# A decoder layer's mixing part with its work planned by due times, memory attention in the attention stream, and the gated conv moved behind it

## The edit

- The planner keeps a clock (`now`), moved on by an estimated cost of each TensorE piece. Work behind a matmul group is registered with a delay (`later`) and enters the list when that time is reached.
- Memory attention units (32) become steps of the same stream as the 288 attention steps: they use the scores' and the accumulator's banks and stand behind a group of attention steps.
- One filler list for all pairs replaces four, with one rate, 1.9, for all steps, 1.4 times that on the first step of a group. Memory keys and values stand between tiles of pair 1; the conv starts once memory attention is done, and its parts 1 to 3 follow pair 3's projections.
- The first scores of a group wait for its own tiles of the pair, not for the pair's last tile.
- The conv's normalised result is written into `mixT` directly, without a store and a load; the memory result goes by way of `mix`, as the attention heads' does; the loads of `mixT` are issued in one go behind the last conv matmuls.
- The accumulator is emptied by one VectorE product for all four parts in place of two and two smaller ones.

The functions `phase`, `fill0` to `fill3`, `heads_turned`, `mem_att` and `mem_q` shown above are gone. The core of the diff:

```diff
-RATE = (2.45, 2.45, 1.7, 1.6)
-GAP = -1.0
+RATE = 1.9
+FIRST = 1.4
...
+    def later(self, dt, what, bank=False):
+        self.waiting.append((self.now + dt, self.no, bank, what))
+        self.no += 1
...
+    def pe(self, cost, *tok):
+        self.put(*tok)
+        self.now += cost
+        self.flush()
+
+    def force(self):
+
+        e = min(e for e in self.waiting if self.free or not e[2])
+        self.now = max(self.now, e[0])
+        self.run(e)
...
-        self.put("hn0", n, b)
-        self.give(b, "tmp", n)
-        self.put("hn1", n)
-        self.put("hn2", n)
-        self.put("hn3", n)
-
-    def turned(self):
-        if self.turn is not None:
-            b, was = self.take()
-            self.put("qT", self.turn, b, was)
-            self.give(b, "QT", self.turn)
-            self.turn = None
-            yield 4 * T128
+        q = self.chains % 2
+        prev, self.slot_user[q] = self.slot_user[q], n
+        self.chains += 1
+        assert prev is None or ("hn3", prev) in self.put_at
+
+        def gained():
+            self.put("hnv", n, b, q, prev)
+            self.give(b, "tmp", n)
+
+        def turned():
+            b2, was2 = self.take()
+            self.pe(4 * T128, "qT", n, b2, was2, q)
+
+            def copied():
+                self.put("QTc", n, b2)
+                self.give(b2, "QT", n)
+
+            self.later(0.3, copied)
+
+        self.put("hn0", n, b, q, prev)
+        self.later(1.3, gained)
+        self.later(3.3, lambda: self.put("hn2", n, q))
+        self.later(5.3, lambda: self.put("hn3", n, q, prev))
+        self.later(7.6, turned, True)
...
-        self.put("vx", n, b)
-        self.give(b, "vx", n)
...
+        def copied():
+            self.put("vx", n, b)
+            self.give(b, "vx", n)
+
+        self.later(0.1, copied)
+        self.made = n
...
+    def unit_ready(self):
+
+        if self.units == 32:
+            return False
+        tg, u = self.units // 8, self.units % 8
+        n = 64 + 4 * tg + 3
+        if self.put_at.get(("QTc", n), 1e9) + 1.5 > self.now:
+            return False
+        return u > 0 or tg == 0 or self.put_at.get(("mc", tg - 1), 1e9) + 4.0 < self.now
+
+    def mem_norm(self, tg):
+        def turned(hm):
             b, was = self.take()
-            self.put("mt", tg, hm, b, was)
-            self.give(b, "mixm", (tg, hm))
-            yield 4 * T128
-
-    def mem_q(self):
+            self.pe(4 * T128, "mt", tg, hm, b, was)
+
+            def copied():
+                self.put("mc", tg, hm, b)
+                self.give(b, "mixm", (tg, hm))
+
+            self.later(0.3, copied)
+
+        for n in range(4):
+            self.later(2.0 + 1.1 * n, lambda n=n: self.put("mq", tg, n))
+            self.later(8.6 + 1.0 * n, lambda n=n: self.put("mb", tg, n))
+            self.later(13.0 + 1.3 * n, lambda n=n: turned(n), True)
+        self.later(7.0, lambda: self.put("mr", tg))
+        if tg == 3:
+            self.later(21.0, self.conv_may)
+
+    def conv_may(self):
+        self.conv_from = self.now
...
+    def conv_fin(self):
+        while ("cr", 3) not in self.put_at:
+            yield None
+        for n in range(16):
+            self.later(2.2 * n, lambda n=n: self.put("cl", n))
+            self.later(2.2 * n + 4.5, lambda n=n: self.put("cf", n))
+
+
+    def fill(self):
+        tile, w = self.tile, self.weights
+        p = [self.tile(1, t, 0, 2) for t in range(16)]
+        for t in range(3):
+            yield from p[t]
+        yield from self.mem_rows(0)
+        for t in range(3, 6):
+            yield from p[t]
+        yield from self.mem_rows(1)
+        yield from p[6]
+        yield from self.mem_k()
+        for t in range(7, 10):
+            yield from p[t]
+        yield from self.mem_v()
+        for t in range(10, 13):
+            yield from p[t]
+        for i in range(4):
+            yield from self.head(64 + i, 3)
+            if i < 3:
+                yield from p[13 + i]
+        w(1.0, 12, 0, 16, ("qkp", 31))
+        w(1.0, 13, 1, 16, ("qkp", 31))
+        w(1.0, 14, 2, 16, ("vp", 31))
+        for i in range(4):
+            yield from self.head(68 + i, 3)
+        while ("s", 1) not in self.put_at:
+            yield None
+        p = [self.tile(2, t, 0, 2) for t in range(16)]
+        for t in range(8):
+            yield from p[t]
+        for tg in (2, 3):
+            for i in range(4):
+                while self.units < 8 * (tg - 1):
+                    if p:
+                        yield from p.pop(0)
+                    else:
+                        yield None
+                yield from self.head(64 + 4 * tg + i, 3)
+                if p:
+                    yield from p.pop(0)
+        w(1.0, 0, 3, 16, ("qkp", 79))
+        w(1.0, 4, 4, 16, ("qkp", 79))
+        for t in p:
+            yield from t
+        w(1.0, 15, 0, 16, ("qkp", 47))
+        w(1.0, 16, 1, 16, ("qkp", 47))
+        w(1.0, 17, 2, 16, ("vp", 47))
+        while self.conv_from is None and ("s", 2) not in self.put_at:
+            yield None
+        p = [self.tile(3, t, 0, 2) for t in range(16)]
+        while self.conv_from is None:
+            yield from p.pop(0)
+        yield from self.conv(0, 3, 4)
+        w(1.0, 1, 3, 16, ("cp", (0, 3, 1)))
+        while ("s", 2) not in self.put_at:
+            yield None
+        for t in p:
+            yield from t
+        w(1.0, 2, 0, 16, ("qkp", 63))
+        w(1.0, 3, 1, 16, ("qkp", 63))
+        self.later(10.0, lambda: self.put("wo29"))
+        yield from self.conv(1, 3, 4)
+        w(1.0, 5, 3, 16, ("cp", (1, 3, 1)))
+        w(1.0, 26, 4, 8, ("cp", (1, 3, 2)))
+        yield from self.conv(2, 0, 3)
+        w(1.0, 30, 0, 8, ("cp", (2, 3, 1)))
+        yield from self.conv(3, 1, 3)
+        w(1.0, 27, 1, 8, ("cp", (3, 3, 1)))
+        w(1.0, 31, 3, 8, ("cp", (3, 3, 2)))
+        self.later(1.0, lambda: self.put("mixl"))
+        yield from self.conv_fin()
...
+    def stream(self):
+        for hp in range(4):
+            for hh in range(2):
+                for g in range(8):
+                    for s in range(g + 1):
+                        yield "a", hp, hh, g, s
+                    for _ in range(4):
+                        if self.unit_ready():
+                            self.units += 1
+                            yield "m", (self.units - 1) // 8, (self.units - 1) % 8
+
+    def scores(self, d):
+        j = len(self.steps)
+        self.steps.append(d)
+        first = d[0] == "m" or d[4] == 0
+        if first:
+            self.before[j] = self.group_end
+        if d[0] == "m" or d[4] == d[3]:
+            self.group_end = j
+        if d[0] == "a":
+            _, hp, hh, g, s = d
+            if (hh, g, s) == (0, 0, 0):
+                self.put("s", hp)
+                if hp == 3:
+                    self.later(2.0, lambda: self.put("wo"))
+            self.last_of[hp] = j
+            while ("QTc", 16 * hp + 2 * g + 1) not in self.put_at or ("vx", 16 * hp + 2 * g + 1) not in self.put_at:
+                if self.made >= 16 * hp + 2 * g + 1:
+                    self.force()
+                else:
+                    next(self.filling)
+        self.pe(0.45 if d[0] == "a" else 0.23, "sc", j)
+        self.put("p", j)
...
+        self.later(4.6, lambda: self.put("en", hp, hh, gp))
+        self.later(6.6, lambda: self.put("ev", hp, hh, gp))
+        self.later(9.2, turned, True)
...
-    def heads_turned(self, every=False):
...
-    def phase(self, att, fill, rate):
...
-    def fill0(self):
...
-    def fill1(self):
...
-    def fill2(self):
...
-    def fill3(self):
...
-        self.phase(self.attn(0), self.fill0(), RATE[0])
-        self.phase(self.attn(1), self.fill1(), RATE[1])
-        self.phase(self.attn(2), self.fill2(), RATE[2])
-        self.phase(self.attn(3), self.fill3(), RATE[3])
-        self.heads_turned(True)
-        self.put("wolast")
...
+        stream, credit, done = self.stream(), 0.0, False
+        self.scores(next(stream))
+        j = 0
+        while True:
+            nxt = next(stream, None)
+            if nxt is not None:
+                self.scores(nxt)
+            self.put("mask", j)
+            credit = min(credit + RATE * (FIRST if j in self.before else 1.0), 3 * RATE)
+            while credit > 0 and not done:
+                c = next(self.filling, 0)
+                done = c == 0
+                if c is None:
+                    break
+                credit -= c
+            self.pe(0.46 if self.steps[j][0] == "a" else 0.23, "pv", j)
+            self.heads(j)
+            j += 1
+            if nxt is None:
+                break
+        while self.waiting or not done:
+            if not done:
+                c = next(self.filling, 0)
+                done = c == 0
+            if self.waiting and (done or c is None):
+                self.force()
         return self.out
...
-                elif kind == "s":
-                    hp, i = a
```

(179 more changed lines are left out.)

594 lines of the change are left out of this document (253 added, 341 removed).

## What the kernel has to compute

```python
h = rmsnorm(x, g_mix[l])
proj = h @ w_in[l]                                          # (B,S,IN_WIDTH)
u, c_gate, b_gate, q, k, v, q_m = jnp.split(proj, split_idx, axis=-1)
y_conv = rmsnorm(short_gated_conv(u, c_gate, b_gate, conv_w[l]), g_conv_out[l])   # 512 channels
y_diff = diff_attention(q, k, v, cos, sin, g_dq[l], g_dk[l],                      # 8 heads, causal
                        lam_q1[l], lam_k1[l], lam_q2[l], lam_k2[l],
                        g_sub[l], lambda_init(l + 1))
kv_m = rmsnorm(mem, g_mem[l]) @ w_mem_kv[l]                 # (B,MEM_LEN,2*MEM_WIDTH)
y_mem = rmsnorm(memory_cross_attention(q_m, kv_m, g_mq[l], g_mk[l]), g_mem_out[l])  # 4 heads
x = x + jnp.concatenate([y_conv, y_diff, y_mem], axis=-1) @ w_o[l]
hf = rmsnorm(x, g_ffn[l])
x = x + (jax.nn.silu(hf @ w_gate[l]) * (hf @ w_up[l])) @ w_down[l]
```

## Where the time went without the edit

| | |
|---|---|
| time, median of 3 | 3258.41 us |
| profiled execution | 3265.9 us, span of the slowest core 3264.4 us |
| TensorE busy | 2901.6 us (89%) |
| VectorE, ScalarE, GpSimd busy | 1432.9, 693.3, 261.3 us |
| granted TensorE clock of the cores, share of full speed | 0.951 to 0.955 |
| the chain of work that ended last | PE 80%, DVE 7%, issue 4%, ACT 4%, DMA 3% |

### Profiler output for the unedited kernel

The page is one execution under the profiler, slowest core; times in us unless marked ns, Lnnn a source line. Parts: engine busy times, 40 slices in busy tenths (PEclk is TensorE's granted clock), DMA queues, the critical chain, the costliest instruction groups (busy, mean ns, idle before and its releaser), DMA issues.

```text
span 3264.4 us, 46245 instructions; the slowest of 8 cores (3251.5 to 3264.4 us)
## 1 busy us (share of the span) xinstructions
PE 2901.6 (89%) x16564; PEld 1433.2 (44%) x16564; DVE 1432.9 (44%) x2732; ACT 693.3 (21%) x1207; POOL 261.3 (8%) x482
## 2 busy tenths in 40 slices
PE   4987888793876677999999999999989999999999
PEld 3644444441444344444444444444434444444444
DVE  4643443343443444233766666420036666661010
ACT  4433333231434445111111111000001111110000
POOL 3401111100111000111000000000000000000000
PEclk9999999896898787999999999999999999999999
DMA  7510220213005312645444444576644444445565
GB/s 195 123 32 4 44 35 4 44 25 82 6 10 92 67 33 43 181 150 166 84 84 84 91 85 83 119 167 137 127 89 86 91 84 85 91 85 103 123 127 131
DMA packets 84845, 285.15 MB, mean 87 GB/s; under 512 B 23696, under 2 KB 38032, under 8 KB 57744
## 3 DMA queue, kind: packets, MB, share of 16 engines
q0 software_dynamic: 24192, 171.98, 30.4%
q1 hardware_dynamic: 60432, 110.23, 10.5%
HBM read 409.05 MB, written 45.09 MB: 139 GB/s over the span
## 4 chain that ended last, share of the span: by engine, by line
PE 80%; DVE 7%; issue 4%; ACT 4%; DMA 3%; POOL 1%; DVEq 0%; ACTq 0%; SPq 0%; POOLq 0%
PE ps L845 32%; PE ps L866 19%; PE ps L633 9%; PE ps L790 7%; PE ps L705 5%; PE ps L689 3%; PE ps L670 2%; PE ps L644 2%; PE ps L603 2%; ACT arena L923 1%; DVE arena L1114 1%; DMA arena<-raw 1%; DVE arena L1168 1%; DVE arena L1172 1%; ACT arena L900 1%
## 5 line engine op out<-in xcount | busy, mean ns | idle before, releaser
L845 PE MATMUL ps<-arena 128*128 128x512 bf16 x4928 | 1077.2, 380 | 25.6 <-ACT arena L1020 12.9
L845 PEld LDWEIGHTS ps<-arena 128*128 128x128 bf16 x4928 | 480.2, 98 | 622.0 <-issue 55.4
L866 PE MATMUL ps<-arena 128*128 128x512 bf16 x2816 | 608.1, 379 | 0.0
L1271 DVE TENSOR_TENSOR arena<-arena,ps 128x512 f32<-128x512 f32 x528 | 362.5, 686 | 361.7 <-PE ps L845 318.3
L866 PEld LDWEIGHTS ps<-arena 128*128 128x128 bf16 x2816 | 275.6, 98 | 332.2
L1271 DVE TENSOR_TENSOR arena<-arena 128x1024 bf16<-128x1024 bf16 (+2 forms) x538 | 361.4, 720 | 68.0 <-DMA arena<-wgu 63.2
L633 PE MATMUL ps<-arena 128*128 128x512 bf16 x1280 | 332.6, 408 | 54.1 <-ACT arena L915 47.3
L689 PE MATMUL ps<-arena 128*128 128x129 bf16 x2176 | 185.8, 232 | 156.4 <-ACT arena L923 73.2
L1271 DVE TENSOR_TENSOR arena<-ps,arena 128x512 bf16<-128x512 f32 (+1 forms) x152 | 104.3, 687 | 485.6 <-PE ps L866 483.5
L923 ACT ACTIVATE arena<-ps 128x1024 bf16<-128x1024 f32 (+1 forms) x288 | 276.9, 975 | 106.4 <-PE ps L670 105.8
L689 PEld LDWEIGHTS ps<-arena 128*128 128x128 bf16 x2176 | 154.2, 104 | 216.4 <-issue 183.9
(11 more groups left out here) (114 smaller groups left out, 1531.8 us busy)
## 6 DMA issues: line engine op xcount, KB each, us to landing
arena<-wgu POOLq DMA_DIRECT2D x88, 1024.0 KB, 8.0
arena<-wd POOLq DMA_DIRECT2D x40, 1024.0 KB, 10.6
arena<-x SPq DMA_DIRECT2D x32, 1024.0 KB, 5.3
arena<-wmix POOLq DMA_DIRECT2D x32, 1024.0 KB, 16.5
run<-arena SPq DMA_DIRECT2D x16, 1024.0 KB, 4.4
arena<-run SPq DMA_DIRECT2D x64, 256.0 KB, 12.7
out<-arena SPq DMA_DIRECT2D x64, 256.0 KB, 15.9
mix<-arena SPq DMA_DIRECT2D x40, 128.0 KB, 2.2
```

The lines of the kernel that those rows point to most:

```text
L845: ins = pe.matmul(bank(b0 + bk), lhsT=lhs[:, kc, :], rhs=rhs[:, kc, :], start=(first and kc == 0), stop=(last and kc == 7), skip_group_che ...
L866: ins = pe.matmul(bank(i), lhsT=places[ch][:, tsl(i)], rhs=w[:, c, :], start=(ch == 0), stop=(ch == NHC - 1))
L1271: dve.tensor_tensor(out=dst, in0=a, in1=b, op=op).then_inc(*up(name, key))
```

## Measured

New time over old: 0.9595, so faster.

| | before | after |
|---|---|---|
| time, median | 3260.53 us | 3130.54 us |
| ratio of the two | | 0.9595, 95% interval 0.9569 to 0.9621 |
| first matmul of the output projection, profiled core | 1313.2 us | 1184.6 us |
| TensorE waits ahead of it, sum over all releasers | 331.6 us | 216.8 us |
| TensorE busy ahead of it | 979.8 us | 962.3 us |

The times are medians of all executions, a few of which were slower at a lower clock; the ratios, and the savings worked out from them, leave those out. The change took off 4.05%, about 130 us (136 were forecast). Nearly all of it lies ahead of the output projection, which on the profiled core now begins 128.6 us earlier: 114.8 us less are waits and 17.5 us less are matmuls, which ran at a higher clock, while small gaps without a named releaser grew by 4 us.

The account below looks back on a forecast made before the run. PE was taken to bound the mixing part, but with waits. The terms 46 + 40 + 40 - 20 + 30 gave about 136 us saved, so 3122 us was predicted, range 3055 to 3215.

Parts of the forecast that it names:

- What bounds: Roughly the first 1325 us, ahead of the output projection: PE bounds the mixing part but waits; what follows is not touched.
- 46 us for the conv's hole: At 750 to 800 us, conv normalisation waits ahead of a mask; putting the conv's end last takes out 46 us.
- 40 us for the value evictions: In ScalarE's queue, queuing each chain piece when due takes out about 40 of the 47.3 us waited for evictions.
- 40 us for other masks, exponentials and chains: From 200 to 1325 us, queuing chain pieces when due takes out 40 of the 110 us these waits cost.
- 20 us back for steps without filler: At the ends of pairs 0, 1 and 3, about 80 to 100 bare steps still wait, costing 20 us.
- 30 us from the clock: PE's clock, granted at 0.77 from 1000 to 1100 us: fewer holes return perhaps 30 us there and around.
- The slower case: Before the output projection, filler runs out early, exposing normalisation and mixed loads at low clock: near 3290 us, slower 0.06.

## Afterwards

### Why the prediction was right in size, and which of its steps were not

The main cause: ScalarE's and VectorE's queues run in the order of the planner's list, and before, a chain was written there in one piece, so that a reciprocal root stood at the head of ScalarE's queue while VectorE was still working on its sum. ScalarE stood 302 us at such roots (165.8 at 32 ends of heads, 136.6 at 80 q and k tiles), with exponentials and value evictions behind them, and TensorE waited for those. Queuing the pieces of these two chains when due in the kernel before, with its filler, steps and conv kept, took 3.5% off (3151.36 us, ratio 0.9648, 0.9623 to 0.9672); the whole change took 4.05% (3130.54 us, ratio 0.9595, 0.9569 to 0.9621). Queuing them at once in the changed kernel lost all of it and more (3279.81 us against 3260.53 before). So about 115 of the 130 us come from the place of chain pieces in the queues. The rest of the change (the new order of filler, steps and conv, and the shorter emptying of the accumulator) is worth 0.5%, some 17 us, and only with it; without it the rest is 0.6% slower than the kernel before. About two thirds of the 115 us are waits and a third is clock: with the chains alone due, the six cores whose clock was not lowered early on waited 240 to 244 us in place of 325 to 334, and ran the same matmuls in 936 to 945 us in place of 974 to 980.

This rests on the queue being strictly in order. Before, at 228 to 232 us, a root waited 3.88 us, and the exponential behind it, whose scores were done by 227.6 us, started at 232.42 us, as the root's second half was ending. The Trainium skill, "Perfetto Trace Analysis", section "Tensor Engine Instruction (MATMUL, LD_WEIGHTS)", calls ScalarE, VectorE and GpSimd strict FIFO; the trace agrees.

Step by step:

- *What bounds.* It was said that TensorE bounds the mixing part but waits, and that what follows is untouched. So it was: from the output projection on both take about 1950 us (3264.4 - 1313.2 = 1951.2, 3133.5 - 1184.6 = 1948.9), and ahead of it the waits fell from 331.6 to 216.8 us.
- *46 us for the conv's hole.* This step failed. It said that putting the conv's end last takes the 45.8 us wait out. Its cause, a normalisation that waits for DMA in front of a mask in VectorE's queue, was kept and moved: the changed kernel has two waits of 17.3 and 17.6 us at 1138 and 1179 us. Leaving the raw loads out, so that the normalisation works on whatever lies in the buffer, brings the changed kernel 35 us down, and the kernel before only 16 us, since there the products next waited for the stores of the normalised tiles. So the wait's net change is 11 us and not 46. The conv's end did not stand behind the masks: the filler ended at 1105 us, with the last pair still running for some 75 us. The first of the two waits stands behind the eight `mixT` loads, the second behind a raw load of 16.62 us issued while three 1024 KB loads of feed-forward weights were moving.
- *40 us for the value evictions.* Right: 47.3 became 6.0 us, 41 less.
- *40 us for other masks, exponentials and chains.* Undersized. Of 109.7 us from 200 to 1325 us before (26.6 masks without the long one, 69.2 exponentials, 13.9 gains) 34.8 were left ahead of the output projection after (10.1, 10.5, 14.2), so 75 us went. The step did not name the heads' ends, which held ScalarE up to 9.8 us at a time; queuing that chain alone when due is worth about 80 us in the kernel before, the tiles' chain alone 34 to 40 us.
- *20 us back for steps without filler.* Not measured by itself. The stretches are there: TensorE 35.05 us busy of 50 at 650 to 700 us, 35.03 of 84.6 from 1100 us to the output projection, at granted clocks of 0.77 and 0.70 of full speed. A wait that was not foreseen is 17.6 us for a weight load at 184 us: the first filler was conv work on weights already there, and is now the next pair's tiles, whose weights are asked for once the first pair's tiles are done.
- *30 us from the clock.* Undersized by some 10. On the profiled core the same 7540 matmuls took 979.8 us before and 962.3 after, 17.5 less, the mean granted clock going from 0.89 to 0.91 of 2.4 GHz. But this core and its neighbour, core 5, were granted only 0.81 to 0.82 from 50 to 150 us, with TensorE busy throughout. The other six cores had 1.00 there, took 933 to 939 us and came to 0.93 to 0.94: about 40 us less than before. What lowered the clock of the two cores is open; it is not a property of the change, as the kernel before with its chains due showed it too, on cores 2 and 3 (0.82).

The sum was near, 136 against 130, by errors that cancelled, which is luck: the hole's 35 us too many were made up by 35 us too few for masks, exponentials and chains, and the clock's 10 us too few stand against the unforeseen weight load of 17.6 us. The 20 us for bare steps were neither seen nor refuted. The slower case (normalisation and mixed loads exposed at the end at a low clock) happened as a mechanism. Its measured price, by the changed kernel without the raw loads, was 35 us of the gain and not a slower kernel.

Open: how much of the last 80 us is due to the eight `mixT` loads ahead of the raw store in SyncE's queue, how much to the feed-forward weights loaded beside the raw tiles, and how much to filler that ran out. Loads in another order, and other rates, were not tried. It is also open how the 115 us divide between the two queues, as the runs moved pieces on both: before, VectorE too stood at unready pieces (84.3 us in 63 waits at a tile's last product for GpSimd's rotary part, 0.6 us after). Why the at-once queues cost TensorE through the gains and the transposed copies in the changed kernel (36.0, 26.9 and 22.2 us) and through evictions and exponentials in the old one is read from waits alone.

### What to carry to other kernels

Look at what the engines that are not the bottleneck wait for: a small instruction that waits in an in-order queue in front of a ready one costs the bottleneck engine, here 302 us of ScalarE's waits and about 115 us of time. Write the pieces of a chain into the list when their inputs are due, and begin with the longest holders, not the most frequent: here 32 ends of heads, up to 9.8 us each, were worth about 80 us, and 80 tiles, up to 4.6 us each, 34 to 40. Look at the granted clock of the profiled core beside that of the others before you price a clock from it. Before counting a DMA wait as gone because it was moved, look at what stands behind it in the queue at its new place, and whether other work is still running there.

### What the runs showed of the hardware that was not expected

- A stall of a few us was paid twice: after a wait of 5.95 us, 8 matmuls of 128x512 took 3.57 us (granted clock 0.53 from 234 to 238 us), where the next 8 took 1.89 us. After a wait of 1.35 us, at 244.7 us, 8 such matmuls took 1.89 us.
- Two cores of one execution were granted 0.81 to 0.82 from 50 to 150 us, while the other six had 1.00 at the same work; their output projection began at 1178 and 1185 us in place of 1160 to 1175.
- Raw tile loads of 128 x 512 values landed in 2.2 to 2.3 us when little else moved (issued from 1133.8 to 1150 us); one issued at 1165.8 us, while three 1024 KB weight loads were moving, took 16.62 us.
- Of the eight loads of mixed tiles (512 and 768 KB) issued in a row, the first two kept SyncE's queue 0.38 and 0.54 us and the other six 2.3 to 4.7 us each, so the next store was issued some 21 us after the first of them (1105.1 to 1126.3 us).
